# One stage for the prelude and the first projection: modulation columns in halves, five rounded weight units run chunk by chunk

## The diff under test

Both stages become one. The `w_ada` pieces of the first two groups are cut so that a piece carries 512 columns of the shift and 512 of the scale; after eight pieces (half 0) the columns of chunks 0 to 3 can be finished, after sixteen those of chunks 4 to 7. They go through nine slots in place of three. The queue brings `x` in four pieces, half 0, the first half of unit 0's weights, four pieces, the second half of those weights, four pieces, unit 1, and then the later groups with a unit behind each. All five units are rounded. PE runs unit 0 chunk by chunk as `ht` comes, for all four row tiles into four PSUM banks; units 1 to 3 likewise chunk by chunk; unit 4 row tile by row tile, with the folds of the later groups behind its second and third tile and at the end. DVE makes the low parts of `ht` among the first sums, and after those the sine and cosine arguments, the later sums and the rotations. The last chunk of each unit stays a plain product, as in units 1 to 3 before.

```diff
+FLIP_BANKS = 3
+SUM_BANK = 3
+HALF_K = DC // 2
+UNIT_BANKS = ((4, 5, 6, 7), (0, 1, 2, 3), (4, 5, 6, 7), (0, 1, 2, 3), (4, 5, 0, 1))
+
...
+    UNITS = 5
+    KR = DC - 1
...
+    def act(self, act, u, chunks):
+        g, s = self.g, self.s
+        cols = g.units[u][2]
+        for k in chunks:
+            if u and k < self.KR - 1:
+                act.wait_ge(s["w_used"], (u - 1) * (self.KR - 1) + k + 1)
+            elif u:
+                act.wait_ge(g.dense, g.through[u - 1])
+            act.activation(g.w_hi[:, k, 0:cols], g.ring[u % RING][:, k, 0:cols], ACT.Copy).then_inc(s["w_whi"], 1)
+
+    def act_unit(self, act, u):
...
+    def pool(self, pool, u):
+        g, s = self.g, self.s
+        cols = g.units[u][2]
+        for k in range(self.KR):
+            pool.wait_ge(s["w_whi"], u * self.KR + k + 1)
+            pool.tensor_tensor(g.w_lo[:, k, 0:cols], g.ring[u % RING][:, k, 0:cols], g.w_hi[:, k, 0:cols].bitcast(F32), ALU.subtract).then_inc(s["w_wlo"], 1)
+
...
+    def pe_first(self, pe, outs, between):
+
+        g, s, cols = self.g, self.s, self.g.units[0][2]
+        for k in range(self.KR):
+            between(k)
+            pe.wait_ge(s["w_hlo"], k + 1)
+            pe.wait_ge(s["w_wlo"], k + 1)
+            for i, out in enumerate(outs):
+                for n, (h, w) in enumerate(self.split(k, i, cols)):
+                    last = pe.matmul(out, h, w, start=(k == 0 and n == 0), stop=False)
+            if k < self.KR - 1:
+                last.then_inc(s["w_used"], 1)
+        between(self.KR)
+        for i, out in enumerate(outs):
+            h, w = self.plain(0, i, cols)
+            pe.matmul(out, h, w, start=False, stop=True).then_inc(g.dense, 1)
+
+    def pe_whole(self, pe, u, outs):
+
+        g, s, cols = self.g, self.s, self.g.units[u][2]
+        g.weights(pe, u)
+        for i, out in enumerate(outs):
+            h, w = self.plain(u, i, cols)
+            pe.matmul(out, h, w, start=True, stop=False)
+        for k in range(self.KR):
+            pe.wait_ge(s["w_wlo"], u * self.KR + k + 1)
+            for i, out in enumerate(outs):
+                for n, (h, w) in enumerate(self.split(k, i, cols)):
+                    last = pe.matmul(out, h, w, start=False, stop=(k == self.KR - 1 and n == 2))
+                if k == self.KR - 1:
+                    last.then_inc(g.dense, 1)
+            if k < self.KR - 1:
+                last.then_inc(s["w_used"], 1)
+
+    def pe_tile(self, pe, u, i, out):
+        g, s, cols = self.g, self.s, self.g.units[u][2]
+        if i == 0:
+            g.weights(pe, u)
+        h, w = self.plain(u, i, cols)
+        pe.matmul(out, h, w, start=True, stop=False)
+        for k in range(self.KR):
+            if i == 0:
+                pe.wait_ge(s["w_wlo"], u * self.KR + k + 1)
+            for n, (h, w) in enumerate(self.split(k, i, cols)):
+                last = pe.matmul(out, h, w, start=False, stop=(k == self.KR - 1 and n == 2))
+        last.then_inc(g.dense, 1)
+
+
+def prelude_and_project(g, proj, ada_in, ada_acc, pos_f, c_act, col, gate_row):
+
...
+                def load_half(ns):
+                    for n in ns:
+                        half, k = n // DC, n % DC
+                        if n >= FIRST_SLOTS:
+                            sp.wait_ge(s["a_used"], n - FIRST_SLOTS + 1)
+                        src = a["w_ada"][0, k * P:(k + 1) * P, 0:2 * ADA].rearrange("p (g n) -> p g n", g=2)
+                        sp.dma_start(slots[n % FIRST_SLOTS], src[:, :, half * BANK:(half + 1) * BANK]).then_inc(s[f"a_p{n % FIRST_SLOTS}"], 16)
+
...
                 sp.dma_start(c_in[:, :], a["c"].rearrange("o (k p) -> p (o k)", p=P)).then_inc(s["a_c"], 16)
-                sp.dma_start(g.x[:, :, :], a["x"][0].rearrange("(i p) d -> p i d", p=P)).then_inc(s["a_x"], 16)
-                load_ada(sp, a, ada_in, ada_loaded, ada_used, 0)
-                load_ada(sp, a, ada_in, ada_loaded, ada_used, 1)
+                for i in range(TT):
+                    sp.dma_start(g.x[:, i, :], a["x"][0, i * P:(i + 1) * P, :]).then_inc(s[f"a_x{i}"], 16)
+                src, _, cols = g.units[0]
+                load_half(range(DC))
+                sp.dma_start(g.ring[0][:, 0:HALF_K, 0:cols], src[:, 0:HALF_K, :]).then_inc(s["a_w0"], 16)
+                load_half(range(DC, DC + HALF_K))
+                sp.dma_start(g.ring[0][:, HALF_K:DC, 0:cols], src[:, HALF_K:DC, :]).then_inc(g.ring_loaded[0], 16)
+                g.loads = 1
+                load_half(range(DC + HALF_K, 2 * DC))
                 g.prefetch(sp, RING)
+                sp.dma_start(bias2[:, :], a["b_ada"][0, 3 * D:5 * D].rearrange("(j p) -> p j", p=P)).then_inc(s["b_small"], 16)
+                sp.dma_start(gain2[:, :], a["g_norm2"][0].rearrange("(k p) -> p k", p=P)).then_inc(s["b_small"], 16)
+                for n, c0 in enumerate((2 * D, 5 * D)):
+                    sp.dma_start(gate_row[:, n, :], a["b_ada"][0:1, c0:c0 + D].partition_broadcast(P)).then_inc(s["b_small"], 16)
+                sp.wait_ge(s["a_used"], FIRST_SLOTS + ADA_SLOTS)
+                for group in range(2, 6):
+                    load_group(group)
+                    g.prefetch(sp, RING + group - 1)
+                g.prefetch(sp, 5 + RING)
 
             @block.gpsimd
...
+                for u in range(RoundedUnits.UNITS):
+                    rounded.pool(pool, u)
...
-                def plain(u, i, out):
-                    w = g.weights(pe, u)
-                    for k in range(DC):
-                        last = pe.matmul(out, g.ht[:, k, i * P:(i + 1) * P], w[:, k, 0:units[u][1]], start=(k == 0), stop=(k == DC - 1))
-                    last.then_inc(g.dense, 1)
-
-                for n in range(1, 5 * TT):
-                    u, i = n // TT, n % TT
-                    if n >= 6:
-                        pe.wait_ge(s["b_ev"], n - 5)
-                    if u in RoundedUnits.UNITS:
-                        rounded.pe(pe, u, i, g.bank[n % 6][:, :])
-                    else:
-                        plain(u, i, g.bank[n % 6][:, 0:units[u][1]])
-                    if u == len(units) - 1:
-                        modulation(i)
...
+                def first_sums(ns):
+                    for n in ns:
+                        half, k = n // DC, n % DC
+                        slot = slots[n % FIRST_SLOTS]
+                        dve.wait_ge(s[f"a_p{n % FIRST_SLOTS}"], 16 * (n // FIRST_SLOTS + 1))
+                        if k == 0:
+                            dve.tensor_scalar(acc[half], slot, c_act[:, k:k + 1], None, ALU.mult).then_inc(s["a_used"], 1)
+                        else:
+                            dve.wait_ge(s["a_used"], n)
+                            dve.scalar_tensor_tensor(acc[half], slot, c_act[:, k:k + 1], acc[half], ALU.mult, ALU.add).then_inc(s["a_used"], 1)
+
+                def columns(half):
+                    at = slice(half * HALF_K, (half + 1) * HALF_K)
+                    both = [x.rearrange("p (g k) -> p g k", g=2)[:, :, at] for x in (col[:, 0:2 * DC], bias[:, :])]
+                    dve.wait_ge(s["a_cols"], half + 1)
+                    step(dve.tensor_tensor(both[0], g.bank[SUM_BANK][:, half * DC:(half + 1) * DC].rearrange("p (g k) -> p g k", g=2), both[1], ALU.add))
+                    scale = col[:, DC + half * HALF_K:DC + (half + 1) * HALF_K]
+                    dve.scalar_tensor_tensor(scale, scale, 1.0, gain[:, at], ALU.add, ALU.mult).then_inc(s["a_col_ready"], 1)
...
+                dve.wait_ge(s["a_c"], 17)
+                first_sums(range(4))
+                dve.wait_ge(s["a_root"], 1)
+                dve.reciprocal(rstd[:, :], rms[:, :]).then_inc(s["a_rstd"], 1)
+                first_sums(range(4, DC))
+                dve.wait_ge(s["a_consts"], 1)
+                columns(0)
+                for k in range(HALF_K):
+                    first_sums((DC + k,))
+                    rounded.dve(dve, k)
+                first_sums(range(DC + HALF_K, 2 * DC))
+                columns(1)
+                for k in range(HALF_K, RoundedUnits.KR):
+                    rounded.dve(dve, k)
                 step(dve.tensor_tensor(ang[:], pos_f[:].unsqueeze(3).to_broadcast([P, 2, TT, HALF]),
                                        g.inv_freq[:].unsqueeze(1).unsqueeze(1).to_broadcast([P, 2, TT, HALF]), ALU.mult))
...
                 dve.tensor_copy(over[:], turn[:]).then_inc(s["b_trig"], 1)
-                rounded.dve(dve)
                 for group in range(2, 6):
-                    sum_ada(dve, c_act, ada_in, ada_acc, ada_loaded, ada_used, group, first=2)
-                dve.wait_ge(ada_used, 6 * DC)
+                    later_sums(group)
...
+                def evacuate(u, i):
+                    c0, cols = units[u]
+                    act.wait_ge(g.dense, TT * u + i + 1)
+                    act.activation(proj[:, i, c0:c0 + cols], g.bank[UNIT_BANKS[u][i]][:, 0:cols], ACT.Copy).then_inc(s["b_ev"], 1)
...
+                for half in range(2):
```

(213 more changed lines are left out.)

62 lines of the change are left out of this document (removed).

## The computation

```python
def rms_norm(x, g):
    xf = x.astype(jnp.float32)
    y = xf * lax.rsqrt(jnp.mean(xf * xf, axis=-1, keepdims=True) + EPS)
    return (y * g.astype(jnp.float32)).astype(x.dtype)
...
        mod = jax.nn.silu(c) @ w_ada[l] + b_ada[l]
        sh1, sc1, gt1, sh2, sc2, gt2 = [m[:, None, :] for m in jnp.split(mod, 6, axis=-1)]

        h = rms_norm(x, g_norm1[l]) * (1.0 + sc1) + sh1
        proj = h @ w_in[l]
        q_lat, kv_lat, k_rope, rq, rk, rv, rg = jnp.split(proj, offs, axis=-1)
```

## Baseline

| what | value |
|---|---|
| measured time, median of 3 | 2823.04 us |
| the profiled execution, first to last instruction (its span) | 2817.0 us |
| PE busy over the span | 93% |
| mean granted PE clock over the span | 0.971 |
| PE busy in 0:25, 25:50, 50:75, 75:100 us | 0.00, 12.19, 24.68, 25.00 us |
| PE busy in 100:125, 125:150, 150:175, 175:200 us | 19.57, 21.81, 25.00, 23.71 us |
| granted PE clock in 25:50 and 100:125 us | 0.73, 0.86 |
| DMA in 0:25, 25:50, 50:75, 75:100, 100:125, 125:150 us | 249, 312, 117, 259, 283, 300 GB/s |
| PE waiting for the low parts made by POOL, 0 to 200 us | 8.6 us in 10 waits |
| first instruction of the next stage's PE work | 195.12 us |

### Its profile

How to read it: one execution, slowest core, us unless ns; L and a number is a source line. 1 busy time by engine, 2 the same in 40 slices (tenths; PEclk the granted TensorE clock), 3 DMA queues, 4 the chain that set the end, 5 groups by cost and what they waited for, 6 DMA issues and landing times. The chain is left out here.

```text
span 2817.0 us, 36989 instructions
## 1 busy us (share of the span) xinstructions
PE 2619.3 (93%) x12984; PEld 2186.8 (78%) x12984; DVE 2125.7 (75%) x3809; ACT 1343.8 (48%) x2125; POOL 902.0 (32%) x737
## 2 busy tenths in 40 slices
PE   4899979999999999999999989997898799999995
PEld 3656768888877899999989867866687688888884
DVE  4657658989687888888888866447434799999985
ACT  3224552547533333333333344444333588878884
POOL 2300024776433565655555521002000311122221
PEclk8999989999999999999999999999999799999998
DMA  7730011546799999999999962222212899999994
GB/s 240 265 123 1 31 62 61 164 128 254 291 332 324 363 367 369 364 355 354 348 350 354 334 216 91 90 85 70 90 62 71 291 402 380 369 371 368 367 359 175
DMA packets 281205, 682.53 MB, mean 242 GB/s; under 512 B 57940, under 2 KB 116052, under 8 KB 277848
## 3 DMA queue, kind: packets, MB, share of 16 engines
q1 hardware_dynamic: 221928, 481.31, 47.8%
q0 software_dynamic: 55664, 176.23, 17.5%
q10 hardware_dynamic: 3456, 23.07, 2.0%
HBM read 649.80 MB, written 55.84 MB: 250 GB/s over the span
## 5 line engine op out<-in xcount | busy, mean ns | idle before, releaser
L3498 ACT ACTIVATE ex_w_hi<-expert_raw 128x1024 fp32r<-128x1024 f32 x384 | 375.7, 1073 | 44.3 <-DMA expert_raw<-in_w 21.2
L2143 POOL DMA_INDIRECT got_rows<-in_u_rows,diff x160 | 244.3, 1527 | 219.6 <-DVE got_rows L2237 182.2
L2168 PE MATMUL bank<-v_hi,peer_w_hi 128*128 128x512 f32 x768 | 300.9, 392 | 8.9 <-DVE peer_w_lo L2271 8.8
L3547 DVE TENSOR_TENSOR ex_w_lo<-expert_raw,ex_w_hi 128x1024 fp32r<-128x1024 f32 x256 | 296.1, 1217 | 8.7 <-ACT ex_w_hi L3498 7.3
L2168 PE MATMUL bank<-v_lo,peer_w_hi 128*128 128x512 f32 x768 | 299.9, 390 | 0.0
L2168 PE MATMUL bank<-v_hi,peer_w_lo 128*128 128x512 f32 x768 | 299.5, 390 | 0.0
L2143 POOL DMA_INDIRECT got_rows<-in_expert_v,diff x160 | 218.3, 1364 | 200.7 <-DVE peer_acc L2242 154.4
L2156 PE MATMUL bank<-h_hi,u_hi 128*128 128x352 f32 x736 | 239.4, 325 | 8.3 <-PEq L94 4.8
L2156 PE MATMUL bank<-h_hi,u_lo 128*128 128x352 f32 x736 | 238.2, 324 | 0.0
L2156 PE MATMUL bank<-h_lo,u_hi 128*128 128x352 f32 x736 | 237.4, 323 | 0.0
L2209 ACT ACTIVATE v_hi<-v_in 128x1024 fp32r<-128x1024 f32 x128 | 133.1, 1058 | 210.2 <-PE bank L2168 137.2
(11 more groups left out here) (558 smaller groups left out, 6596.5 us busy)
## 6 DMA issues: line engine op xcount, KB each, us to landing
expert_raw<-in_w SPq DMA_DIRECT2D x384, 512.0 KB, 8.0
v_in<-in_expert_v SPq DMA_DIRECT2D x128, 512.0 KB, 5.9
u_in<-in_u_tiles SPq DMA_DIRECT2D x118, 512.0 KB, 6.1
ada_in<-in_w_ada SPq DMA_DIRECT2D x48, 512.0 KB, 5.0
ring<-in_w_in SPq DMA_DIRECT2D x11, 2048.0 KB, 8.5
gates_by_key<-spread ACTq DMA_DIRECT2D x20, 1024.0 KB, 8.4
gate_in<-gates_by_key SPq DMA_DIRECT2D x320, 64.0 KB
ring<-in_w_out SPq DMA_DIRECT2D x4, 2048.0 KB, 8.4
```

What stands on the lines that cost most here:

```text
L2143: pool.indirect_dma_start(out=got[:, n % RINGS, :], out_offset=None, in_=table, in_offset=bass.IndirectOffsetOnAxis(ap=rows_at[:, n % ROWS ...
L2168: last = pe.matmul(g.bank[2 + o][:, :], x[:, par, e, i * P:(i + 1) * P], v[par][:, e, c], start=(first and n == 0), stop=(final and i < FU ...
L3498: act.activation(hi[kind][:, c, :], raw_piece(raw, u * PIECES + c), ACT.Copy).then_inc(s["r_hi"], 1)
L3547: dve.tensor_tensor(lo[which][:, c, :], raw_piece(raw, u * PIECES + c), hi[which][:, c, :].bitcast(F32), ALU.subtract).then_inc(s["r_lo"], 1)
```

## On the chip

Faster: a run takes 0.55% less time than it did.

The changed kernel takes 2807.28 us in the median of four runs (2804.50 to 2814.65), the kernel before 2823.59 us in the runs beside it. The ratio is 0.9945, with a 95% interval of 0.9929 to 0.9961, so 11 to 20 us are gone. The profiled execution has a span of 2802.7 us (2804.58 us measured) where it was 2817.0.

The account below looks back on a forecast made before the run. The first 194 us were bound by PE waiting for modulation columns; after the change DVE ends last, near 159 us, plus about 6 us of gate rows: near 165 us, 29 us saved. Forecast 2794 us, between 2783 and 2807 us.

Parts of the forecast that it names:

- the stage sets the total: First 194 us: later stages start only when this one is over; it ends near 165 us, 29 us saved.
- Unit 0 earlier by 17 us: Unit 0 on PE: four chunks run while the second half loads, so it ends at 58 us, 17 us earlier.
- Up to 14 us of waits gone from units 1 to 3: Units 1 to 3 on PE: 82.8 us before, twelve rounded tiles are 68.9 us, so up to 14 us go.
- by PE alone the stage would end near 158 us: First stage, PE's work only, folds included: it would end near 158 us.
- should keep up: Units 1 to 3: POOL keeps pace with PE, which spends 2.8 us per chunk.
- but then DVE ends last: End of the first stage: DVE ends near 159 us, three gate rows add about 6 us, stage ends near 165 us.
- that work is unchanged: DVE from first later sum to the step behind the rotations: again 95.2 us, starting at about 64 us.
- PE, fed chunk by chunk, stays at the lower clock: First stage, strongest slower case: clock 0.73, stage ends near 206 us, kernel 2835 us; chance of slower 0.03.

## Review

### Why the prediction was too high in its gain

**The main cause, first.** VectorE (DVE), which adds up the modulation weights, and GpSimd (POOL), which makes the low parts of the weight units, work side by side in this stage and slow each other, and the weights of a unit are issued behind DVE's sums on the same queue. So DVE's chain became longer, unit 4's weights came late, and TensorE (PE) waited for their low parts. With most of POOL's low-part work in units 2 to 4 left out, the next stage began at 165.40 us in place of 177.14, near where the forecast had the end of this one (165 us), and the kernel took 2795.64 us. Unit 4's own low parts were shorter in that kernel too, so it does not tell how much of the gain came by earlier weights and how much by PE's wait itself.

**That the stage sets the total, and that the change shortens it: right.** The next stage starts 18.0 us earlier (195.12 to 177.14 us) and the kernel takes 2807.28 us in place of 2823.59. The forecast had 29 us for the stage and 2794 us for the kernel.

**Unit 0 earlier by 17 us, at 58 us: nearly.** It ended at 61.1 us, 13.9 us earlier. The second half of the columns was ready at 47.6 us, 1.6 us later than estimated, and the chunks behind it ran at first at the lower clock: from 49.9 to 53.2 us the granted clock was 0.50 and a product of 416 columns took 0.55 us, later 0.35.

**Up to 14 us of waits gone from units 1 to 3: right.** They took 70.6 us in place of 82.8, against 68.9 for tiles without any wait. Most of a unit's products run while its low parts are still being made. Running these units row tile by row tile again cost 6.0 us of the stage.

**The first step that failed: "by PE alone the stage would end near 158 us".** It took 23 us for the four tiles of unit 4, because POOL "should keep up". That holds for units that go chunk by chunk, where PE spends 2.8 us per chunk. Unit 4 is left row tile by row tile, where a chunk is 0.7 us of PE work and the first tile needs all seven low parts. Its weights landed at 131.5 us, when unit 3 had just ended, so no low part was ready, and they came from POOL about 2.2 us apart: the first tile lasted 16.1 us in place of 5.74, and the second 7.9 us at a granted clock of 0.71. These two make 12.5 us of the 18 by which PE's path ended late, at 176 us and not at 158. That late weights and the row-tile order make this wait together is shown from both sides: with only the queue position of those weights moved forward the first tile took 5.72 us and the stage ended 9.1 us earlier (kernel 2795.91 us); with unit 4 run chunk by chunk and its weights as late as before, the unit took 23.0 us. But in the latter kernel the stage ended only 3.6 us earlier, at 173.50 us, so this step alone does not make up the missing gain.

**The second step that failed: "but then DVE ends last", near 165 us.** DVE's chain was under-sized, and it was not the last. It was put at 95.2 us as before, because "that work is unchanged", from 64 us on. It began at 66.35 us and lasted 101.4. The work is unchanged but its neighbour is not: now the low parts of three units, not two, fall into the time of the sums, and the mean sum step grew from 1.52 to 1.80 us. Without PE's wait this chain would have ended the stage at 173.50 us, still some 8 us after the forecast. With the low parts of units 2 to 4 cut to 16 columns the mean sum step was 1.28 us, the sums ended at 141.4 us in place of 150.3, and the stage ended 11.7 us earlier. The Trainium skill, on the page "SBUF — State Buffer", section "SBUF: two separate sides", says that a VectorE operation with two SBUF inputs and a GpSimd operation that reads SBUF take one shared port pair in turn, the other being blocked for the whole instruction. The trace agrees in kind: side by side a sum step and a low part take up to 2.1 and 2.3 us, alone 1.28 and 1.27. It does not agree to the letter: strictly in turn, and if each held the ports for the whole length recorded for it alone, a pair would take 2.55 us, but the six sum steps from 87.51 us followed each other every 2.2 us.

**How the two hang together.** One queue brings the groups and the units. It issues a unit's weights only when the group ahead has been summed but for its last three pieces, so slower sums make later weights (unit 4's landed at 125.1 us where the low parts were cut and at 131.5 us where they were not): in the changed kernel units 2, 3 and 4 landed at 84.9, 108.2 and 131.5 us, each just when PE came for it. Two chains of nearly equal length were the result. PE's unit 4 ended the stage; without its wait DVE's chain ended it 3.6 us earlier; without the rotations in DVE's chain alone nothing moved (177.02 us); with both the stage ended 12.9 us earlier, at 164.26 us, and the kernel took 2791.92 us. That kernel leaves the rotations out, so that it comes near the forecast 2794 us does not bear the forecast out.

**What was feared and did not come:** that PE, fed chunk by chunk, stays at the lower clock. In 25:50 us the granted clock was 1.00, where it had been 0.73. Only the first products, from 32.4 to 36.1 us, were 0.35 us apart, as in a later stretch at 0.50, though the profile gives 1.00 for them; from 36.9 us on they were 0.19 us apart.

**A small term not foreseen:** of the 18.0 us about 1.9 were lost again in the first part of the next stage, where the same PE work showed a mean granted clock of 0.94 in place of 0.97. Why it fell there was not tried.

### What to carry to other kernels

When an engine's work is said to be unchanged, look at what will now run beside it: here the same sums grew by 8 us of busy time (42.6 to 50.5) because another unit's low parts moved next to them. Weights that are issued behind work of another engine inherit that engine's delays, so their place in the queue is part of the schedule; moving one load forward by five pieces was worth 9.1 us of the stage. And an order that needs all pieces at once shows the whole delay of late pieces, while one that goes piece by piece hides it: with the same late weights the four tiles of a unit took 23.0 us one way and 37.2 us the other, 1.7 us of these in a tile behind a fold.

### What the runs showed of the hardware that was not expected

The low part takes POOL 1.27 us when it runs alone and 2.25 us in the median beside DVE's sums, and the sum step goes from 1.28 to 2.1 us; neither engine keeps its own pace. A waiting PE paid twice: after a first tile with gaps of 0.6 to 1.3 us before each chunk the granted clock stood at 0.50, the lower level, from 147.74 to 152 us, products were recorded at 0.63 us in place of 0.39, and the second tile took 7.9 us in place of 5.74.

The fold of the later column sums (16 products that each make a single column) was followed by a lower granted clock as well, in one kernel straight after two tiles without a wait. Behind it a tile of unit 4 took 7.43 us at a mean of 0.77 in the changed kernel, 7.67 us at 0.75 with the weights moved forward, and 8.45 us at 0.67 with the low parts cut, which is the kernel without a wait; the last tile took 5.75 to 5.76 us at 1.00 in all three. So a fold cost here its own 3.5 to 5.0 us and 1.7 to 2.7 us more behind it.
